# Three buffers for gathered rows in a mixture-of-experts stage, and gathers issued three steps ahead

**Profiler page.** The page is one execution under the profiler, slowest core; times in us unless marked ns, Lnnn a source line. Parts: engine busy times, 40 slices in busy tenths (PEclk is TensorE's granted clock), DMA queues, the critical chain, the costliest instruction groups (busy, mean ns, idle before and its releaser), DMA issues. The chain is left out here.

```text
span 1816.6 us, 32228 instructions
## 1 busy us (share of the span) xinstructions
PE 1513.3 (83%) x11799; PEld 955.9 (53%) x11799; DVE 706.2 (39%) x1187; ACT 392.4 (22%) x692; POOL 236.6 (13%) x250
## 2 busy tenths in 40 slices
PE   5999998955899989999399999979962698877945
PEld 3444444634666667666299999954432232322312
DVE  2011111915565656565354546424455011111119
ACT  1000002201343434444133333310110011100103
POOL 0000000020101010000031313102231011111021
PEclk8999999977999999999599999989985799999977
DMA  8434233032999999898244354452213686775644
GB/s 329 140 119 160 99 118 98 2 109 83 360 346 335 357 320 374 307 357 285 70 139 138 104 139 115 131 205 70 70 50 101 238 278 227 236 234 174 219 158 188
DMA packets 248303, 344.47 MB, mean 190 GB/s; under 512 B 20284, under 2 KB 150989, under 8 KB 248150
## 3 DMA queue, kind: packets, MB, share of 16 engines
q1 hardware_dynamic: 218024, 279.11, 46.1%
q0 software_dynamic: 15360, 48.88, 7.6%
q10 hardware_dynamic: 14784, 14.68, 2.5%
HBM read 522.77 MB, written 27.44 MB: 303 GB/s over the span
## 5 line engine op out<-in xcount | busy, mean ns | idle before, releaser
L322 PE MATMUL ps<-w_w,g_arena 128*128 128x512 f32 x512 | 228.3, 605 | 7.8 <-issue 4.2
L1403 PE MATMUL ps<-mix_x_hi,mix_w_hi 128*128 128x352 f32 x576 | 189.6, 329 | 19.5 <-DVE mix_x_lo L1367 17.1
L1403 PE MATMUL ps<-mix_x_hi,mix_w_lo 128*128 128x352 f32 x576 | 189.0, 328 | 0.0
L1403 PE MATMUL ps<-mix_x_lo,mix_w_hi 128*128 128x352 f32 x576 | 187.9, 326 | 0.0
L322 PEld LDWEIGHTS ps<-w_w,g_arena 128*128 128x128 f32 x512 | 97.6, 193 | 127.3 <-issue 126.0
L948 PE MATMUL ps<-g_ident,att_k_pg 128*128 128x128 f32 x1024 | 138.9, 279 | 30.8 <-DVE att_kT L1126 29.9
L2070 PE MATMUL ps<-we_w_gu,ex_xT 128*32 128x512 f32 x1344 | 150.9, 601 | 8.0 <-DMA we_w_gu<-w_exp_up 7.0
L948 PEld LDWEIGHTS ps<-g_ident,att_k_pg 128*128 128x128 f32 x1024 | 117.5, 143 | 53.9 <-issue 50.2
L1445 DVE TENSOR_TENSOR mix_w_lo<-mix_w_raw,mix_w_hi 128x1024 fp32r<-128x1024 f32 x73 | 125.7, 1753 | 33.9 <-ACT mix_w_hi L1430 25.7
L1266 ACT COPY att_kT<-ps 128x512 f32<-128x512 f32 x128 | 74.9, 585 | 250.8 <-PE ps L948 250.8
L1577 PE MATMUL ps<-mo_w_o,m_mT 128*128 128x512 f32 x256 | 115.6, 608 | 11.0 <-DMA mo_w_o<-w_o 11.0
(11 more groups left out here) (377 smaller groups left out, 1879.7 us busy)
## 6 DMA issues: line engine op xcount, KB each, us to landing
we_w_gu<-w_exp_gate SPq DMA_DIRECT2D x168, 512.0 KB
we_w_dn<-w_exp_down SPq DMA_DIRECT2D x84, 1024.0 KB
we_w_gu<-w_exp_up ACTq DMA_DIRECT2D x160, 512.0 KB
att_k_pg<-cache_k SPq DMA_DIRECT2D x256, 256.0 KB, 6.2
att_v_pg<-cache_v SPq DMA_DIRECT2D x256, 256.0 KB, 5.4
mix_w_raw<-w_in SPq DMA_DIRECT2D x49, 512.0 KB
g_arena<-w_ada SPq DMA_DIRECT2D x16, 1024.0 KB
y_rows<-g_arena POOLq DMA_DIRECT2D x21, 512.0 KB, 6.4
```

Source lines behind the costliest of these rows:

```text
L322: last = nc.tensor.matmul(ps[:, b, :], g.hT[:, k, t * P:(t + 1) * P], w[s][:, k, :], start=(k == 0), stop=(k == KD - 1))
L1403: last = nc.tensor.matmul(out, w[p][:, at], v[:, x, :], start=(i == 0 and k == 0), stop=(i == len(w_chunks) - 1 and k == 2))
```

**Starting point.**

- time, median of 3 runs: 1803.24 us
- the profiled execution's own time: 1818.29 us
- its span: 1816.6 us
- TensorE matmul busy: 1513.3 us (83%)
- VectorE busy: 706.2 us (39%)
- GpSimd busy: 236.6 us (13%)
- mean HBM-side traffic of the DMA queues: 190 GB/s

**Computes.**

```python
pg = softmax(t @ w_gr + b_gr); gi = argmax(pg)            # one of 4 groups
el = (t @ w_er + b_er).reshape(-1, 4, 4)[gi]
tw, ti = top_k(softmax(el), 2)                            # two of its 4 experts
tw = tw / sum(tw) * pg_top
hg = einsum('nd,edf->nef', t, w_eg)
hu = einsum('nd,edf->nef', t, w_eu)
a = silu(hg) * hu * comb[..., None]                       # comb: tw at the chosen experts, else 0
out = einsum('nef,efd->nd', a, w_ed)
```

**Change tried.** The rows get a third buffer; the block of memory they share with the results grows from four to five pieces. GpSimd issues three gathers ahead of its loop, and in round i the gather for step i + 3 in front of the store of step i. The waits are adapted to three buffers.

```diff
-        spare = g.arena[:, NT * D:NT * D + 4 * D].rearrange("p (a n) -> p a n", a=4)
-        x, y = [spare[:, s, :] for s in range(2)], [spare[:, 2 + s, :] for s in range(2)]
+        spare = g.arena[:, NT * D:NT * D + 5 * D].rearrange("p (a n) -> p a n", a=5)
+        XB = 3
+        x, y = [spare[:, s, :] for s in range(XB)], [spare[:, XB + s, :] for s in range(2)]
...
-        x_in = m.sems("x_in", 2)
+        x_in = m.sems("x_in", XB)
...
                 def gather(i):
-                    s = i % 2
-                    if i >= 2:
+                    s = i % XB
+                    if i >= XB:
                         for half in range(2):
-                            pool.wait_ge(xT_full[half], i - 1)
+                            pool.wait_ge(xT_full[half], i - XB + 1)
...
-                gather(0)
-                gather(1)
+                for i in range(XB):
+                    gather(i)
                 for i in range(STEPS):
-                    if i + 2 < STEPS:
-                        gather(i + 2)
+                    if i + XB < STEPS:
+                        gather(i + XB)
                     store(i)
...
                 def x_transposes(i):
-                    s = i % 2
-                    pe.wait_ge(x_in[s], 16 * (i // 2) + 16)
+                    s = i % XB
+                    pe.wait_ge(x_in[s], 16 * (i // XB) + 16)
```

**Estimate beforehand.** TensorE was taken to set the experts stage's pace, standing still for late arrivals, mostly gathered rows. 33.7 + 6 - 13 = about 27 us off, so 1803 becomes 1776 us, range 1760 to 1794.

**After the run.** New time over old: 0.9851, so faster.

The changed kernel took 1776.72 us (median of 4 runs, 1768.28 to 1780.54) against 1801.72 us of the kernel before, a ratio of 0.9851 with a 95% interval of [0.9818, 0.9884]: 25.0 us less.

A forecast was written before the change was run, and what follows sets the result against it.

The forecast's parts named there:

- waits for gathered rows that go: Experts stage, transposes on line 2056: twelve waits beyond the first gather, 33.7 us in sum, would all go.
- TensorE clock that comes back: Transposes and down projection run slower after idling, about 2.5 us; half of twelve stretches pay some, 6 us return.
- new waits for weights: Gate-and-up projection: single-buffered expert weights would sometimes arrive last, costing 13 us, two more steps like one costing 7.0.
- the earlier issue: GpSimd's gathers: three buffers would let rows needed at 1617.68 be requested where the gather at 1594.64 stands.
- the lead of a gather: GpSimd's gathers: rows would be asked for 11.7 us sooner, more than any of the twelve waits.
- The strongest way to the other side: Experts stage: seven more steps wait 7.0 us for weights, 49 us against 33.7 saved, about 1818 us; slower: chance 0.05.

**Why the prediction was right.**

It said 1776 us, by waits for gathered rows that go (33.7 us), TensorE clock that comes back (6 us) and new waits for weights (13 us). The time was 1776.72 us.

The main cause of the gain is the moment at which a gather is issued. In GpSimd's program of the kernel before, the gather for the next-but-one step stands behind the store of an earlier step, which waits for the results of a down projection. The store just ahead of a gather that was issued at 1606.32 shows it:

```profile
1605.43 0.58 POOL L2037 DMA_DIRECT2D y_rows<-g_arena  x1 [9.82 <-DVE g_arena L2119]
```

From there to the transposes that read the rows the gather had about 5 us. With gathers asked for one step further ahead, in the same place of the loop, and only two buffers, the kernel took 1769.28 us against 1807.96 of the kernel before on the same chip; with three buffers and gathers asked for as late as before it took 1807.86. So the whole gain is in the order. The prediction laid the earlier issue to the three buffers, but the third, which the change is named after, isn't needed: the transposes that free a buffer end before the down projection whose result GpSimd waits to store, so at the issue of the next gather the buffer has long been free.

*The 33.7 us of waits for rows would go.* They did: the thirteen waits, 51.2 us, became one of 16.5 us, that for the first gather. The reason given, that the lead of a gather grows by more than any of these waits, holds, but the lead was only half of it. With no weights loaded after the first step the kernel in its old order waited for no gather but the first either, and took 1745.0 us, the same as the changed kernel treated likewise (1743.63). So gathers were late only while expert weights were being loaded. From issue to landing a gather took 7.4 us in the median with three buffers and the old order, more than its lead of about 5 us; in the changed kernel it took 4.5 to 11.7 us, median 5.7, and with no weights loaded after the first step the median was 4.5. That it is the DMA engines which gathers and weights compete for fits their busy share, 0.64 in the stage of the kernel before and 0.28 there without these loads, but no run separates them from the memory behind them. The Trainium skill, page "DMA: Bandwidth & Descriptors", section "Queues, rings and completion order", says that each DMA engine takes turns between the queues that have work for it, a packet at a time; the vanished waits agree with that, though no run here shows the turns themselves.

*About 6 us of clock would come back, as half of the twelve late gathers pay part of 2.5 us.* It was more: for the same 2226 matmuls of the stage TensorE was busy 267.48 us before and 257.96 after, 9.5 us less, at a mean granted clock of 0.94 and 0.96 of the full 2.4 GHz. Half of the twelve was right, and the price of one was set too low: behind six of the waits the transposes and the down projection took 1.7 to 3.0 us more than their usual 1.04 + 3.64, 12.3 us together, of which a part was lost again elsewhere in the changed kernel. The dearest of the six:

```profile
1688.32 1.97 PE L2056 MATMUL ps<-g_ident,g_arena 128*128 128x128 f32 x8 [3.88 <-DMA g_arena<-h_rows,g_slot_list]
1690.22 5.71 PE L2092 MATMUL ps<-we_w_dn,ex_aT 128*32 128x512 f32 x32
```

*About 13 us of new waits for weights, two more steps like the one that had waited 7.0 us.* This was the mis-sized term on the other side: waits for gate and up weights went from 7.4 to 15.1 us, 7.7 us more. The mechanism was as stated. The single-buffered weights became the last to arrive in more places, but the new waits were of 0.4 to 2.2 us each; the one bad step stayed, at 7.2 us.

So by the profiles the sum is 33.7 + 9.5 - 7.7 = 35.5 us for the stage, against the 33.7 + 6 - 13 = 27 of the prediction; the medians differed by 25.0 us, and by 30.7 us when both were timed again on another chip. The profile of before is that of an execution above all the timed ones of the first comparison (1818.29 us against at most 1812.14), so its waits are somewhat longer than those of a usual execution. With three buffers and the gathers asked for as late as before, in an execution near its median, such waits were 30.8 us and the stage took 314.86 us, 31.8 us more than the changed kernel's 283.07. That the forecast met the first median to a microsecond is therefore partly luck, two terms being off by 3.5 and 5.3 us to the same side; what remains between 35.5 and 25 to 31 us isn't told apart by these runs.

The strongest way to the other side, seven more steps that each wait 7.0 us for weights and a time of about 1818 us, didn't come. The change adds no wait ahead of a weight load. The loads of a step are released by TensorE's and ScalarE's progress, and both came earlier; the mean DMA traffic of the stage went from 212 to 240 GB/s and the DMA share from 0.64 to 0.72.

**What to carry to other kernels.**

Where an engine waits for a load that has a free buffer, look first at what stands ahead of its issue in the program of the issuing engine: here a store that waits for a late result held back a gather that could have gone a step earlier, and asking one step further ahead with the same two buffers gave all of the gain. Try order and buffer count apart: the third buffer alone measured 0.9994 of the time before. The Trainium skill, page "Perfetto Trace Analysis", section "Optimization Strategy", reads a gap that repeats as a possible lack of buffers; here the gap repeated twelve times, and buffers were not what was lacking. And count what the next late arrival takes: longer waits for single-buffered weights took back 7.7 of the 33.7 us, and loading weights still costs the changed kernel's stage 33.4 us (283.07 us, and 249.71 with no weights loaded after the first step).

**What the runs showed of the hardware.**

The length of a wait didn't by itself decide whether TensorE's clock fell. In the changed kernel's timeline two waits of the same length ended differently:

```profile
1596.60 7.07 PE L2071 MATMUL ps<-we_w_gu,ex_xT 128*32 128x512 f32 x64 [2.19 <-DMA we_w_gu<-w_exp_up]
...
1651.83 5.34 PE L2093 MATMUL ps<-we_w_dn,ex_aT 128*32 128x512 f32 x32 [2.19 <-issue]
```

Behind the first the 64 matmuls took their usual 7.07 us; behind the second 32 took 5.34 us instead of 3.64. The granted clock of the two stretches:

```profile
1596.60:1603.61 7.01, 7.01 (x65) 2.36 (x65) 0.00 (x0) 0.00 (x0) 0.87 (x1) 1.00 0.88 320
1651.83:1657.17 5.34, 5.34 (x36) 1.86 (x40) 0.00 (x0) 0.00 (x0) 0.00 (x0) 0.68 0.03 10
```

It stayed at 1.00, the level of 2.4 GHz, behind the first, and the mean of 0.68 behind the second says that TensorE ran part of that stretch at 1.2 GHz. What went before differed: ahead of the first wait TensorE had run for 23 us without one, and in the 30 us ahead of the second it had stood for 4.76 and 2.42 us. The kernel before has a shorter wait that was followed by slow matmuls and a longer one that was not:

```profile
1484.85 1.09 PE L2056 MATMUL ps<-g_ident,g_arena 128*128 128x128 f32 x8 [2.32 <-DMA g_arena<-h_rows,g_slot_list]
1485.87 5.34 PE L2092 MATMUL ps<-we_w_dn,ex_aT 128*32 128x512 f32 x32
...
1501.06 1.09 PE L2056 MATMUL ps<-g_ident,g_arena 128*128 128x128 f32 x8 [2.61 <-DMA g_arena<-h_rows,g_slot_list]
1502.08 3.64 PE L2092 MATMUL ps<-we_w_dn,ex_aT 128*32 128x512 f32 x32
```

The granted clock was 0.68 in the down projection behind the wait of 2.32 us and 1.00 in the one behind 2.61 us. So what a wait costs beyond its own length is read from the rows behind it, not from the wait.
